# One kernel, two blocks: the bit search spread over more projection units, three selections ahead of attention, and a selection without its scaling step

## The chip, the cores and the metric

One core of one Trainium2 chip. The metric is the device time of one execution in microseconds (us). The data are float32; products that must be exact to float32 are made of three float32r matmuls (high and low parts).

## The reference, cut to what matters

The kernel computes two blocks. The first (two layers of a gated causal convolution and pooling) lies before the change. The second projects x with w_in and runs three mixers, of which the third selects keys:

```python
def dsa_attention(q, k, v, qi, ki, wi):            # second block, mixer C, per block of 128 queries
    topk = min(TOPK_MAX, s // 4)                   # 256
    idx_logits = einsum('bthd,bsd->bths', qiblk, ki)
    score = einsum('bth,bths->bts', wiblk * idx_scale, relu(idx_logits))
    score = where(allowed, score, -inf)            # chunk-causal
    _, sel = lax.top_k(score, topk)                # ties: the lower key first
    ...
    logits = q . k_sel * scale - slope * |qpos - sel|
    p = softmax(where(sel_ok, logits, -inf)); out = p . v_sel
```

Mixer A is a gated MLP over blocks of 128 positions with a layer norm, mixer B is differential attention (4 heads, two softmaxes a head). The three outputs go through w_out, a layer norm, an FFN and a second layer norm.

## The kernel before, in words

The engines run their own programs, written out by hand, and meet at semaphores. Queries are cut into 8 tiles of 128. Only tiles 2 to 7 have more than 256 keys and need a selection.

*Threshold by bits.* For tiles 2 to 7 the kernel finds the 256th largest score of each query as a bit pattern: 31 steps from the high bit down. In a step VectorE writes a candidate (`cand`, L1563), counts the keys at or above it for tiles 2, 4 and 7 (L1567, `COUNT_TILES`), while ScalarE counts for tiles 3, 5 and 6 with Sign and an accumulator (`bit_signs`, L972, `SIGN_TILES`); then VectorE sets or clears the bit (L1571, L1572). A step can't begin before the last is through. The scratch of these counts lies in the projection slots 12 and 13 (`S_SPARE`, `S_SPARE2`), which units 12 and 13 fill later. `sign_settle` (L1577 to L1591) removes the ambiguity that Sign leaves at equal scores.

*What runs beside it.* TensorE first makes eight chunks of V (L2235), then the units 2 to 13 of the projection (L2268, 48 matmuls each). Ahead of unit n+2 ScalarE rounds its weights (`unit_hi`, L961) once unit n is done, GpSimd forms the low part (`unit_lo`, L662), and ScalarE copies unit n out of PSUM (L1009, L1011, L1013). SP loads the raw weights. ScalarE's queue orders all of it: for unit n it holds `unit_hi(n + 2)`, the copy, then the bit steps of that unit. Before, there is one step behind each chunk of V (8), two behind each of units 2 to 11 (20), and the last three are ahead of the copy of unit 12 (`BITS_LAST`). VectorE puts mixer A's norm (`mixer_norm`, L1601 to L1608) behind step 9, its scale behind step 11, and its four output pieces (`mixer_out`, L1625, L1628) behind steps 20 to 23. The copy of unit 13 waits for `bits_done`, which VectorE signals behind the last step and ahead of `sign_settle`.

*Attention.* 48 items in order: for each query tile i (a round, i = 0 to 7) four of mixer B (it = 0 to 3) and two of mixer C. An item goes: logits by TensorE (L2337; for a selected tile of mixer C, L2333 adds `sel_bias` with a matmul by `one_id`), bias and minimum by VectorE (`biased`, L1675), exponential by ScalarE (L1024), for B the difference of the two by VectorE (`combine`, L1686 to L1689), transposes by TensorE (L2351), copies by ScalarE (L1034), product with V by TensorE (L2369). Logits run two items ahead. VectorE's queue for item k is `biased(k + 1)`, `combine(k)`, then a quarter of `select(i + 1, it)`, so the selection of tile i+1 lies in round i, over its four B items. In round 4 VectorE also has the variance and the scale of mixer B's norm.

*Selection* (`select`, L1647 to L1658), four steps: the scores get their sign back and the keys above the threshold are counted; the keys equal to it are marked and numbered by a running sum (L1652); those within the quota are kept; the kept and the larger ones become 0 and all others -2^100 in `sel_bias`.

Of the kernel before, what the change touches and what calls it, by code (L numbers as in the profile page):

```python
# [10 lines left out]
ALU = mybir.AluOpType  # L11
# [7 lines left out]
TT = T // P  # L19
# [40 lines left out]
MASKED = -(2.0 ** 100)  # L60
# [4 lines left out]
SEL0 = TOPK // P  # L65
N_TS = TT - SEL0
N_SEL = sum(i + 1 for i in range(SEL0, TT))
BITS = 31
SIGN_TILES = (3, 5, 6)
COUNT_TILES = (2, 4, 7)  # L70
BITS_IN_V = TT
BITS_LAST = 12


def column(i):
# [4 lines left out]
def sel_at(i):  # L80

    return P * sum(j + 1 for j in range(SEL0, i))
# [16 lines left out]
UNIT_SLOT = [S_AU, S_AU + 1] + [S_BQ + n for n in range(8)] + [S_CQ + n for n in range(4)]  # L99
MIX_AFTER = 6  # L100
ROUND_STEPS = 2.4


def pieces(n):
# [62 lines left out]
def build(nc, x, c, w_ada, b_ada, g_pre, w_in, w_conv, w_pool, pool_scale, w_out, g_post,  # L167
# [11 lines left out]
    with ExitStack() as ctx:  # L179
# [411 lines left out]
        def _(pool):  # L591
# [18 lines left out]
            for i, w in enumerate(WINDOWS):  # L610
                own.did(g.tensor_scalar(win_fix[:, i, :], iota_t[:], float(w), 1.0 / w, ALU.min, ALU.mult))
            own.did(g.iota(bit_no[:], pattern=[[-1, 32]], base=BITS - 1, channel_multiplier=0))
            own.did(g.tensor_copy(one_id[:], identity[:]))
            for b in range(CH // 2):
                for m in range(2):
                    own.did(g.memset(q_scale[64 * m:64 * m + 64, b:b + 1], CD ** -0.5 / slope(2 * b + m)))
# [95 lines left out]
        def _(act):  # L712
# [254 lines left out]
            def bit_signs(s_):  # L967

                act.wait_ge(cand_ready, s_ + 1)
                for i in SIGN_TILES:  # L970
                    q = column(i)
                    A(sign_out[i], score[:, sel_at(i):sel_at(i) + keys(i)], ACT.Sign,  # L972
                      bias=f32(cand[:, q:q + 1]), accum_out=cnt[:, q:q + 1]).then_inc(signs_done, 1)
# [5 lines left out]
            for t in range(TT):  # L979
                act.wait_ge(vc_done, TT + t + 1)  # L980
                o = bank[0][:, (t % 2) * HALF:(t % 2 + 1) * HALF]
                if t == 0:
                    act.wait_ge(x_kept, 32)
                A(av_nat[:, t, :], o[:, 0:A_W], ACT.Gelu_apprx_tanh).then_inc(vc_copied, 1)
                A(cv_nat[:, t, :], o[:, A_W:HALF], ACT.Copy).then_inc(vc_copied, 1)
                bit_signs(t)
            act.wait_ge(wsT_done, 1)
            A(wsT, bank[2][:, 0:AG * P].rearrange("p (g t) -> p g t", g=AG), ACT.Copy).then_inc(wsT_copied, 1)
            act.wait_ge(dist_iota, 1)
# [4 lines left out]
            for n in range(2, N_UNITS):  # L994
                unit_hi(n + 2)
                if n == MIX_AFTER - 2:
                    act.wait_ge(ln_var, 1)
                    A(ln_stat[:, 1], ln_stat[:, 1], ACT.Sqrt).then_inc(ln_rstd, 1)
                if n == N_UNITS - 3:
                    act.wait_ge(mix_ready, MIX_CHUNKS)  # L1000
                if n == N_UNITS - 1:
                    act.wait_ge(bits_done, 1)
                if n == BITS_LAST:
                    for s_ in range(BITS_IN_V + 2 * (n - 2), BITS):
                        bit_signs(s_)
                    act.wait_ge(signs_done, len(SIGN_TILES) * BITS)
                o = bank[1 - n % 2][:]
                if n < 6:
                    A(proj[:, UNIT_SLOT[n], :], o, ACT.Copy, scale=BQK ** -0.5 / slope(n - 2)).then_inc(p3_copied, 1)  # L1009
                elif 10 <= n < 12:  # L1010
                    A(proj[:, UNIT_SLOT[n], :], o, ACT.Copy, scale=q_scale[:, n - 10:n - 9]).then_inc(p3_copied, 1)  # L1011
                else:
                    A(proj[:, UNIT_SLOT[n], :], o, ACT.Copy).then_inc(p3_copied, 1)  # L1013
                if n < BITS_LAST:
                    for r in range(2):
                        bit_signs(BITS_IN_V + 2 * (n - 2) + r)

            def exps(item):

# [184 lines left out]
        def _(dve):  # L1204
# [331 lines left out]
            def tile(i):  # L1536
                return score[:, sel_at(i):sel_at(i) + keys(i)]
# [82 lines left out]
            def mixer_out(c_):  # L1620
# [6 lines left out]
                u_ = proj[:, S_AU + b, a * HALF:(a + 1) * HALF]  # L1627
                v.tensor_tensor(u_, t_, u_, ALU.mult).then_inc(mix_ready, 1)  # L1628

            for s_ in range(BITS):  # L1630
                bit_step(s_)
                if s_ == 9:
                    mixer_norm()
                if s_ == 11:
                    mixer_scale()
                if 20 <= s_ < 20 + MIX_CHUNKS:
                    mixer_out(s_ - 20)
            dve.sem_inc(bits_done, 1)
            sign_settle()
            own.did(v.tensor_tensor(thr_s[:], f32(thr[:]), sign[:], ALU.mult))  # L1640

            def select(i, step):

                q, n = column(i), keys(i)
                t1, eq = thr_s[:, q:q + 1], buf_b[:, 0:n]
                if step == 0:
                    own.did(v.tensor_scalar(tile(i), tile(i), sign[:, q:q + 1], None, ALU.mult))  # L1647
                    own.did(v.tensor_scalar(eq, tile(i), t1, 0.0, ALU.is_gt, ALU.add, accum_out=cnt[:, q:q + 1]))
                    own.did(v.tensor_scalar(cnt[:, q:q + 1], cnt[:, q:q + 1], -1.0, float(TOPK), ALU.mult, ALU.add))
                if step == 1:  # L1650
                    own.did(v.tensor_scalar(eq, tile(i), t1, None, ALU.is_equal))
                    own.did(v.tensor_tensor_scan(eq, eq, eq, 0.0, ALU.bypass, ALU.add))  # L1652
                if step == 2:
                    own.did(v.tensor_scalar(eq, eq, cnt[:, q:q + 1], None, ALU.is_le))
                    own.did(v.scalar_tensor_tensor(eq, tile(i), t1, eq, ALU.is_equal, ALU.mult))
                if step == 3:
                    own.did(v.scalar_tensor_tensor(eq, tile(i), t1, eq, ALU.is_gt, ALU.add))
                    v.tensor_scalar(sel_bias[:, sel_at(i):sel_at(i) + n], eq, -1.0, -MASKED, ALU.add, ALU.mult)\  # L1658
                        .then_inc(sel_done, 1)
                    dve.wait_ge(sel_done, i - SEL0 + 1)  # L1660

# [60 lines left out]
            def ob_scale(a):  # L1722
# [9 lines left out]
                    r4 = ss.unsqueeze(3).broadcast_to([P, TT // 2, BH, BV])  # L1732
                v.tensor_tensor(o4, o4, r4, ALU.mult).then_inc(ob_normed, 1)

            dve.wait_ge(dist_ready, 1)
            biased(0)
            for k in range(N_ITEMS):
                i, it = divmod(k, ITEMS)
                if k + 1 < N_ITEMS:
                    biased(k + 1)  # L1740
                if it < BH:
                    combine(k)
                if it < 4 and SEL0 <= i + 1 < TT:
                    select(i + 1, it)
                if k < MIX_CHUNKS:
                    b, a = divmod(k, 2)
                    dve.wait_ge(s_hi, SP_MIX + k + 1)
                    v.tensor_tensor(act_lo[:, b, a * HALF:(a + 1) * HALF],
                                    proj[:, S_AU + b, a * HALF:(a + 1) * HALF],
                                    f32(act_hi[:, b, a * HALF:(a + 1) * HALF]), ALU.subtract).then_inc(s_lo, 1)  # L1750
                if k == MIX_CHUNKS:
                    dve.wait_ge(pool_lo, N_UNITS + 2)
                    dve.sem_inc(lo_ready, N_UNITS + 2)
                if i and it == 0:
                    c_out(i - 1)
                if i and it == 3:
                    c_low(i - 1)
                if it == 5:
                    ob_squares(i)
                if k == 4 * ITEMS + 1:  # L1760
                    ob_variance(0)
                if k == 4 * ITEMS + 4:
                    ob_scale(0)
# [816 lines left out]
```

## Time and profile before

| | |
|---|---|
| runs, median | 2215.85 us (2213.18, 2215.85, 2215.92) |
| the profiled execution | 2213.1 us, span of its instructions 2211.3 us |
| mean granted clock of TensorE | 0.978 of full speed |
| busy, of the span | TensorE 95%, VectorE 50%, ScalarE 34%, GpSimd 9% |
| chunks of V with bit steps | about 937 to 981 us |
| projection units 2 to 13 | about 981 to 1117 us |
| attention, 48 items | about 1121 to 1349 us |

Times inside the execution count from the first instruction. The profile takes one execution; its time differs a little from the median of the runs. "Busy" of TensorE counts a matmul from start to modelled end, so what tells is where it waits. The granted clock has two levels, 1.0 (2.4 GHz) and 0.5 (1.2 GHz); a number in between is a stretch with both.

### The profile page before, as it was taken

The page shows a single profiled execution, that of the slowest core. Times are in us where ns is not written, and L with a number is a line of the kernel's source. Part 1 is how long each engine was busy: PE and PEld are TensorE (multiplying, and loading weights), DVE is VectorE, ACT ScalarE, POOL GpSimd, SP SyncE. Part 2 cuts the span into 40 slices and gives each one's busy share as a digit, 9 for nine tenths or more (in the row PEclk, how much of TensorE's full clock was granted, in tenths as well). Part 3 has the DMA queues.
Part 4 walks back from the last instruction along what each step waited for, and adds up shares of the span by engine and source line. Part 5 has one row for each costly group of instructions (what it writes and reads, how often), then busy time and mean ns, then how long its engine had stood idle before and what let it go on. Part 6 is the DMA issues. An engine that isn't in the chain of part 4 may idle for free.

```text
span 2211.3 us, 25871 instructions
## 1 busy us (share of the span) xinstructions
PE 2111.0 (95%) x9834; PEld 1695.2 (77%) x9834; DVE 1105.4 (50%) x1714; ACT 747.6 (34%) x1195; POOL 208.2 (9%) x171
## 2 busy tenths in 40 slices
PE   5999999999999999999978998999999999999996
PEld 4888888878888877688855667868788888888875
DVE  7744463663324473868778873573312222221236
ACT  3311124431112444655765653342111111111123
POOL 1000002300000330202200000310000000000005
PEclk7999999999999999999979999999999999999998
DMA  8433333222111422201200003221211111121122
GB/s 298 151 117 95 95 107 93 77 67 67 48 47 47 127 77 86 60 10 39 57 20 1 1 1 115 86 68 52 62 47 43 43 57 47 38 61 53 50 84 105
DMA packets 227500, 154.75 MB, mean 70 GB/s; under 512 B 6597, under 2 KB 215638, under 8 KB 227286
## 3 DMA queue, kind: packets, MB, share of 16 engines
q1 hardware_dynamic: 220800, 134.53, 20.0%
q0 software_dynamic: 4608, 16.78, 2.3%
q10 hardware_dynamic: 2006, 2.31, 0.3%
q8 instruction: 53, 0.87, 0.2%
q14 instruction: 33, 0.27, 0.0%
HBM read 145.21 MB, written 8.39 MB: 69 GB/s over the span
## 4 chain that ended last, share of the span: by engine, by line
PE 84%; DVE 9%; ACT 4%; issue 2%; POOL 1%; ACTq 0%; DMA 0%; DVEq 0%; POOLq 0%; SPq 0%
PE pair L2032 36%; PE pair L2049 19%; PE pair L2482 8%; PE pair L2268 5%; PE pair L2235 3%; PE pair L2090 3%; PE pair L2369 2%; PE pair L2337 2%; DVE act_region L1675 1%; PE pair L2351 1%; PE pair L2061 1%; PE pair L2256 1%; ACT proj L972 1%; DVE w_lo L1299 1%; PE pair L2102 1%
## 5 line engine op out<-in xcount | busy, mean ns | idle before, releaser
L1305 DVE TENSOR_TENSOR w_lo<-w_raw,w_hi 128x1024 fp32r<-128x1024 f32 x101 | 123.8, 1225 | 672.5 <-ACT w_hi L756 672.3
L756 ACT ACTIVATE w_hi<-w_raw 128x1024 fp32r<-128x1024 f32 x102 | 108.2, 1061 | 804.1 <-PE pair L2032 623.1
L2032 PE MATMUL pair<-act_hi,w_hi 128*128 128x512 f32 x1168 | 361.3, 391 | 1.8 <-ACT v_all L912 1.8
L2032 PE MATMUL pair<-act_lo,w_hi 128*128 128x512 f32 x1168 | 359.6, 389 | 0.0
L2032 PE MATMUL pair<-act_hi,w_lo 128*128 128x512 f32 x1168 | 359.6, 389 | 0.0
L2032 PEld LDWEIGHTS pair<-act_hi,w_hi 128*128 128x128 f32 x1168 | 218.9, 188 | 48.9 <-ACT v_all L912 2.2
L2032 PEld LDWEIGHTS pair<-act_hi,w_lo 128*128 128x128 f32 x1168 | 219.2, 188 | 45.7
L2032 PEld LDWEIGHTS pair<-act_lo,w_hi 128*128 128x128 f32 x1168 | 219.2, 188 | 45.6
L2049 PE MATMUL pair<-act_hi,w_hi 128*128 128x512 f32 x608 | 244.3, 402 | 3.7 <-DVE act_lo L1318 2.0
L2049 PE MATMUL pair<-act_hi,w_lo 128*128 128x512 f32 x608 | 238.4, 392 | 0.0
L2049 PE MATMUL pair<-act_lo,w_hi 128*128 128x512 f32 x608 | 238.0, 391 | 0.0
L1299 DVE TENSOR_TENSOR w_lo<-w_raw,w_hi 128x1024 fp32r<-128x1024 f32 x96 | 124.7, 1300 | 199.4 <-ACT w_hi L749 192.5
L749 ACT ACTIVATE w_hi<-w_raw 128x1024 fp32r<-128x1024 f32 x94 | 99.6, 1059 | 253.5 <-PE pair L2049 232.2
L2049 PEld LDWEIGHTS pair<-act_hi,w_hi 128*128 128x128 f32 x608 | 114.9, 189 | 31.3 <-issue 6.3
L2049 PEld LDWEIGHTS pair<-act_lo,w_hi 128*128 128x128 f32 x608 | 115.1, 189 | 25.5 <-issue 2.4
L2049 PEld LDWEIGHTS pair<-act_hi,w_lo 128*128 128x128 f32 x608 | 114.8, 189 | 24.5
L2369 PEld LDWEIGHTS pair<-v_all,act_region 128*128 128x128 f32 x576 | 72.4, 199 | 34.8 <-issue 18.4
L2369 PE MATMUL pair<-v_all,act_region 128*128 128x128 f32 (+1 forms) x576 | 81.4, 289 | 2.7 <-ACT act_region L1034 2.7
L2482 PE MATMUL pair<-f_hi,w_hi 128*128 128x512 f32 x256 | 79.1, 390 | 3.6 <-ACT w_hi L756 3.6
L2337 PE MATMUL pair<-proj 64*128 64x512 f32 (+3 forms) x288 | 71.1, 575 | 9.8 <-DVE neg_max L1675 6.6
L1024 ACT ACTIVATE act_region<-act_region,neg_max 128x128 f32<-128x128 f32 (+7 forms) x96 | 73.4, 768 | 19.6 <-DVE neg_max L1675 19.6
L2482 PE MATMUL pair<-f_hi,w_lo 128*128 128x512 f32 x256 | 78.8, 389 | 0.0
(390 smaller groups left out, 3178.0 us busy)
## 6 DMA issues: line engine op xcount, KB each, us to landing
w_raw<-w_in SPq DMA_DIRECT2D x76, 512.0 KB, 3.7
w_raw<-w_out SPq DMA_DIRECT2D x48, 512.0 KB, 3.9
w_raw<-w_gu SPq DMA_DIRECT2D x48, 512.0 KB, 3.7
w_raw<-w_down SPq DMA_DIRECT2D x32, 384.0 KB, 3.0
act_region<-w_ada SPq DMA_DIRECT2D x16, 512.0 KB, 13.5
sq<-w_ada POOLq DMA_DIRECT2D x16, 512.0 KB, 3.8
sq_sum<-w_ada POOLq DMA_DIRECT2D x16, 512.0 KB, 4.8
yT<-x SPq DMA_DIRECT2D x8, 512.0 KB, 7.1
```

Source lines behind the costliest of these rows:

```text
L749: A(w_hi[u % 2][:], w_raw[u % 2][:], ACT.Copy).then_inc(hi_ready, 1)
L756: A(w_hi[s_][:], w_raw[s_][:], ACT.Copy).then_inc(hi_ready, 1)
L1024: A(prob[item % 3][m][:, 0:n], prob[item % 3][m][:, 0:n], ACT.Exp, scale=-1.0, bias=neg_max[:, item % 3, m, n > HALF:(n > HALF) + 1], accu ...
L1299: v.tensor_tensor(w_lo[u % 2][:], w_raw[u % 2][:], f32(w_hi[u % 2][:]), ALU.subtract)\
L1305: v.tensor_tensor(w_lo[s_][:], w_raw[s_][:], f32(w_hi[s_][:]), ALU.subtract)\
L2032: i = mm(bank[pair][:, h * HALF:(h + 1) * HALF], w[slot][:, k, :], a[:, k, h * HALF:(h + 1) * HALF], start=(k == 0 and w is w_hi and a is ...
L2049: i_ = mm(o, w[u % 2][:, k, :], x_[:, k, tokens], start=(k == order[0] and w is w_hi and x_ is hi), stop=(k == order[-1] and w is w_lo))
L2090: i = mm(bank[pair][:, half(h)], w[slot][:, k, :], a[:, k, half(h)], start=(k == 0 and w is w_hi and a is act_hi), stop=(k == KT - 1 and w ...
L2268: i_ = mm(bank[pair][:, h * HALF:(h + 1) * HALF], w[u % 2][:, k, :], a[:, k, h * HALF:(h + 1) * HALF], start=(k == 0 and w is w_hi and a i ...
L2337: i_ = mm(bank[m][:, off:off + w], proj[at, q_, i * P:(i + 1) * P], proj[at, k_, a:a + w], start=not picked, stop=True)
L2369: i_ = mm(o, probT[g % 2][:, t * P:(t + 1) * P], w, start=(t == 0), stop=(t == i))
L2482: i_ = mm(bank[2 + r][:, half(h)], w[slot][:, k, :], x_[:, k, half(h)], start=(k == 0 and w is w_hi and x_ is f_hi), stop=(k == n - 1 and ...
```

## The change

The bit steps are dealt out anew: 1, 1, 1, 2, 1, 1, 1, 2 behind the eight chunks of V (10), and 2, 2, 3, 2, 3, 2, 3, 2, 2 behind units 2 to 10 (21). Unit 11 and the copy of unit 12 have none. The mixer's pieces keep their place by unit: norm behind the last step of unit 2, scale behind the last of unit 3, the four output pieces from the first step of unit 7 on (steps 22 to 25). `sign_settle` and the whole selections of tiles 2, 3 and 4 (`EARLY_SEL`) come between the last step and attention, and `bits_done` is signalled behind them. The selections of tiles 5, 6 and 7 lie in rounds 1, 2 and 3. In the selection the marks of equal keys are kept in a buffer of their own (`same`), so that two operations go: one comparison with the quota is joined to the product with the marks, and the last step writes 1 for a masked key and 0 for a kept one; the factor -2^100 moves into `one_id`.

```diff
-BITS_IN_V = TT
-BITS_LAST = 12
+BITS_IN_V = (1, 1, 1, 2, 1, 1, 1, 2)
+BITS_IN_UNIT = {2: 2, 3: 2, 4: 3, 5: 2, 6: 3, 7: 2, 8: 3, 9: 2, 10: 2}
+EARLY_SEL = (SEL0, SEL0 + 1, SEL0 + 2)
...
-            own.did(g.tensor_copy(one_id[:], identity[:]))
+            own.did(g.tensor_scalar(one_id[:], identity[:], MASKED, None, ALU.mult))
...
-                bit_signs(t)
+                for s_ in bits_in_v(t):
+                    bit_signs(s_)
...
-                if n == BITS_LAST:
-                    for s_ in range(BITS_IN_V + 2 * (n - 2), BITS):
-                        bit_signs(s_)
+                if n == 12:
                     act.wait_ge(signs_done, len(SIGN_TILES) * BITS)
...
-                if n < BITS_LAST:
-                    for r in range(2):
-                        bit_signs(BITS_IN_V + 2 * (n - 2) + r)
+                for s_ in bits_in_unit(n):
+                    bit_signs(s_)
...
+            out_at = bits_in_unit(MIX_AFTER + 1)[0]
             for s_ in range(BITS):
                 bit_step(s_)
-                if s_ == 9:
+                if s_ == bits_in_unit(2)[-1]:
                     mixer_norm()
-                if s_ == 11:
+                if s_ == bits_in_unit(3)[-1]:
                     mixer_scale()
-                if 20 <= s_ < 20 + MIX_CHUNKS:
-                    mixer_out(s_ - 20)
-            dve.sem_inc(bits_done, 1)
+                if out_at <= s_ < out_at + MIX_CHUNKS:
+                    mixer_out(s_ - out_at)
             sign_settle()
...
+                same = proj[:, S_SPARE2 if i in EARLY_SEL else S_AU, 0:n]
...
                 if step == 1:
-                    own.did(v.tensor_scalar(eq, tile(i), t1, None, ALU.is_equal))
-                    own.did(v.tensor_tensor_scan(eq, eq, eq, 0.0, ALU.bypass, ALU.add))
+                    own.did(v.tensor_scalar(same, tile(i), t1, None, ALU.is_equal))
+                    own.did(v.tensor_tensor_scan(eq, same, same, 0.0, ALU.bypass, ALU.add))
                 if step == 2:
-                    own.did(v.tensor_scalar(eq, eq, cnt[:, q:q + 1], None, ALU.is_le))
-                    own.did(v.scalar_tensor_tensor(eq, tile(i), t1, eq, ALU.is_equal, ALU.mult))
+                    own.did(v.scalar_tensor_tensor(eq, eq, cnt[:, q:q + 1], same, ALU.is_le, ALU.mult))
                 if step == 3:
-                    own.did(v.scalar_tensor_tensor(eq, tile(i), t1, eq, ALU.is_gt, ALU.add))
-                    v.tensor_scalar(sel_bias[:, sel_at(i):sel_at(i) + n], eq, -1.0, -MASKED, ALU.add, ALU.mult)\
+                    v.scalar_tensor_tensor(sel_bias[:, sel_at(i):sel_at(i) + n], tile(i), t1, eq, ALU.is_le, ALU.subtract)\
                         .then_inc(sel_done, 1)
...
+            for i in EARLY_SEL:
+                for step in range(4):
+                    select(i, step)
+            dve.sem_inc(bits_done, 1)
             dve.wait_ge(dist_ready, 1)
             biased(0)
...
-                if it < 4 and SEL0 <= i + 1 < TT:
-                    select(i + 1, it)
+                if it < 4 and i and i + len(EARLY_SEL) + 1 < TT:
+                    select(i + len(EARLY_SEL) + 1, it)
```

## Rows read from the trace of the kernel before

**Rows 1.** The page, busy time, share of the span and instructions of each engine.
```profile
PE 2111.0 (95%) x9834; PEld 1695.2 (77%) x9834; DVE 1105.4 (50%) x1714; ACT 747.6 (34%) x1195; POOL 208.2 (9%) x171
```

**Rows 2.** The chain of waits, 935 to 1215 us: start, duration (us), what.
```profile
937.39 43.53 PE pair L2235 x192
...
1037.42 0.95 ACT w_hi L961
1040.96 65.58 PE pair L2268 x288
```

**Rows 3.** The timeline of TensorE: start, duration (us); in brackets idle before and releaser.
```profile
1040.96 0.47 PE L2268 MATMUL pair<-act_hi,w_hi 128*128 128x512 f32 x1 [0.71 <-POOL w_lo L662]
...
1120.67 0.60 PE L2337 MATMUL pair<-proj 64*128 64x128 f32 x5 [3.27 <-ACT proj L1013]
...
1480.60 0.47 PE L2061 MATMUL pair<-act_hi,w_hi 128*128 128x512 f32 x1 [2.03 <-DVE act_lo L1808]
```

**Rows 4.** The timeline of VectorE, from the settling to the first item of attention.
```profile
1118.42 0.17 DVE L1577 TENSOR_SCALAR cand<-thr 128x3 f32<-128x3 f32 x1 [0.15 <-DVE thr L1572]
...
1124.27 0.29 DVE L1675 CUSTOM_DVE_ANT_0 act_region<-pair,buf_a 128x128 f32<-128x128 f32 x1
```

**Rows 5.** Waits of TensorE, 1196 to 1300 us: total us, times, longest us.
```profile
PE pair L2333 <- DVE neg_max L1675: 7.8, 4, 2.9
PE pair L2337 <- DVE neg_max L1675: 3.1, 6, 0.9
```

**Rows 6.** Busy time in stretches: length, each engine, granted clock (PEclk), DMA share.
```profile
1140.00:1144.00 4.00, 4.00 (x16) 2.37 (x15) 2.88 (x13) 2.15 (x9) 0.00 (x0) 0.50 0.00 0
1144.00:1148.00 4.00, 4.00 (x20) 2.52 (x20) 3.79 (x12) 2.13 (x7) 0.00 (x0) 0.67 0.02 4
...
1212.00:1215.00 3.00, 3.00 (x8) 0.84 (x8) 2.90 (x7) 1.72 (x4) 0.00 (x0) 0.52 0.00 0
...
1245.00:1248.00 3.00, 3.00 (x11) 1.35 (x10) 2.89 (x9) 1.95 (x4) 0.00 (x0) 0.60 0.00 0
...
1481.00:1484.00 3.00, 3.00 (x9) 2.38 (x8) 3.00 (x6) 1.66 (x3) 0.00 (x0) 0.52 0.58 172
```

**Rows 7.** The timeline of VectorE: two candidates in a row, and a piece of mixer_out.
```profile
1034.40 0.23 DVE L1563 TENSOR_SCALAR cand<-thr,bit_val 128x6 int32<-128x6 int32 x1
...
1038.02 0.23 DVE L1563 TENSOR_SCALAR cand<-thr,bit_val 128x6 int32<-128x6 int32 x1
...
1068.99 0.69 DVE L1628 TENSOR_TENSOR proj<-pair,proj 128x512 f32<-128x512 f32 x1
```

**Rows 8.** Lines of the selection: ns min/median/max over its six tiles (384 to 1024 keys).
```profile
L1647 DVE TENSOR_SCALAR score<-score,sign x6: 415/582/747, 1139.3 to 1269.3; 128x384 f32<-128x384 f32 x1, 128x512 f32<-128x512 f32 x1, 128x640 f32<-128x640 f32 x1, 128x768 f32<-128x768 f32 x1
...
L1648 DVE TENSOR_SCALAR_CACHE_REDUCE buf_b<-score,thr_s x6: 614/946/1279, 1139.8 to 1270.1; 128x384 f32<-128x384 f32 x1, 128x512 f32<-128x512 f32 x1, 128x640 f32<-128x640 f32 x1, 128x768 f32<-128x768 f32 x1
...
L1651 DVE TENSOR_SCALAR buf_b<-score,thr_s x6: 415/581/746, 1143.7 to 1276.2; 128x384 f32<-128x384 f32 x1, 128x512 f32<-128x512 f32 x1, 128x640 f32<-128x640 f32 x1, 128x768 f32<-128x768 f32 x1
...
L1652 DVE TENSOR_TENSOR_SCAN buf_b<-buf_b x6: 958/1625/2292, 1144.1 to 1277.0; 128x384 f32<-128x384 f32 x1, 128x512 f32<-128x512 f32 x1, 128x640 f32<-128x640 f32 x1, 128x768 f32<-128x768 f32 x1
...
L1655 DVE SCALAR_TENSOR_TENSOR buf_b<-score,thr_s,buf_b x6: 617/951/1283, 1147.1 to 1284.1; 128x384 f32<-128x384 f32 x1, 128x512 f32<-128x512 f32 x1, 128x640 f32<-128x640 f32 x1, 128x768 f32<-128x768 f32 x1
```

**Rows 9.** The timeline of ScalarE at the head of attention.
```profile
1119.61 1.01 ACT L1013 ACTIVATE proj<-pair 128x1024 f32<-128x1024 f32 x1
1120.64 1.28 ACT L1024 ACT_TABLE_LOAD   x1
1124.60 0.40 ACT L1024 ACTIVATE act_region<-act_region,neg_max 128x128 f32<-128x128 f32 x1 [2.68 <-DVE neg_max L1675]
```

**Rows 10.** The timelines of GpSimd and VectorE beside mixer_norm.
```profile
1004.32 3.90 POOL L662 TENSOR_TENSOR w_lo<-w_raw,w_hi 128x1024 fp32r<-128x1024 f32 x1 [8.39 <-ACT w_hi L961]
...
1006.00 3.30 DVE L1605 TENSOR_TENSOR proj<-v_all 128x1024 f32<-128x1024 f32 x1
...
1010.59 1.22 DVE L1605 TENSOR_TENSOR proj<-v_all 128x1024 f32<-128x1024 f32 x1
```

More of the change, by code:

```diff
@@ L70 @@
 COUNT_TILES = (2, 4, 7)
-BITS_IN_V = TT
-BITS_LAST = 12
+BITS_IN_V = (1, 1, 1, 2, 1, 1, 1, 2)
+BITS_IN_UNIT = {2: 2, 3: 2, 4: 3, 5: 2, 6: 3, 7: 2, 8: 3, 9: 2, 10: 2}
+assert sum(BITS_IN_V) + sum(BITS_IN_UNIT.values()) == BITS
+EARLY_SEL = (SEL0, SEL0 + 1, SEL0 + 2)
 def column(i):
@@ L101, with bits_in_v, bits_in_unit @@
 ROUND_STEPS = 2.4
+def bits_in_v(t):
+    return range(sum(BITS_IN_V[:t]), sum(BITS_IN_V[:t + 1]))
+def bits_in_unit(n):
+    at = sum(BITS_IN_V) + sum(k for n_, k in BITS_IN_UNIT.items() if n_ < n)
+    return range(at, at + BITS_IN_UNIT.get(n, 0))
 def pieces(n):
```

## The prediction, made before the changed kernel was run

> **What bounds the kernel now.** I read the page first: TensorE is busy 95% of the span [rows 1], so only a stretch where it waits, or where its clock is down, can give or cost time. The change touches two such stretches. The first is the projection units, 981 to 1117 us. The chain of waits, read there second, has one place that matters: ScalarE rounds unit 7's weights (L961) only when unit 4's bit steps have left its queue, GpSimd forms the low part, and TensorE starts unit 7, 0.71 us late [rows 2, 3]. From there TensorE runs six units without a stop in 65.58 us, 10.93 a unit [rows 2]. The second is attention. At its head TensorE idles 3.27 us before the first logits [rows 3]: ScalarE is still at the last three bit steps. VectorE then does the settling of the bits, and only at 1124.27 the first biased logits [rows 4]. Third, the waits of TensorE in 1196 to 1300 us, the rounds of query tiles 4 to 6: 7.8 + 3.1 = 10.9 us on VectorE's L1675 [rows 5], because the selection of the next tile stands between two items on VectorE. Last, the granted clock: 0.50 (1.2 GHz) from the head into 1144 us, and 0.52 and 0.60 behind two of those waits, at 1212 and 1245 us [rows 6].
>
> **The change, part by part.**
>
> *The spread of the bits.* A bit step takes 1038.02 - 1034.40 = 3.62 us where ScalarE and VectorE alternate [rows 7]. In the eight chunks of V, 5.44 us each by the matmuls (eight in the 43.5 us of L2235 in the chain [rows 2]), the two second steps fit: a chunk's copies may be late by a whole chunk, since the banks alternate. Units 2 and 3 keep two steps each, so the mixer's norm and scale come at the same moments as before. Unit 4 now has three. ScalarE's queue then holds one step more ahead of the rounding of unit 7: that moves from 1037.42 to 1041.04, GpSimd with it, and unit 7 starts at 1044.58 and not at 1040.96 [rows 2, 3, 7]. TensorE's idle time there grows from 0.71 to 4.3 us. **Cost +3.6 us**, fully on the path. Behind the moved rounding, SP's load of unit 9's weights, which waits for GpSimd's low part of unit 7, moves by the same 3.6 us and has most of a unit's 10.93 to spare; nothing else waits in GpSimd's queue.
>
> Behind an idle time like this the clock falls: after 2.03 us without a matmul at 1480.60 it was 0.52 for the next 3 us [rows 3, 6]. Three us at half rate lose 1.5; I take 1.6. By the Trainium skill (TensorE: Matmul & The Clock Gate, HAM oscillation) an idle gap that is long enough makes the array restart at half rate; the trace agrees with the row just named.
>
> Are later units late too? After unit 7's rounding at 1041.0, units 5 to 10 hold 2, 3, 2, 3, 2, 2 steps. A unit with k steps takes ScalarE 3.62 k plus about 0.9 for its rounding and copy (an estimate: rounding 0.95 and copy near 1.0, less the 0.9 in which it waits for the next candidate anyway). Four pieces of mixer_out, each two operations like the one of 0.69, sit between steps 22 to 26 [rows 7], some 4.3 us after overlaps. Unit 11's rounding comes at 1041.0 + 10 x 3.62 + 4 x 0.9 + 4.3 = 1085.1, its weights are ready 3.6 later (1037.42 to 1040.96 [rows 2]), at 1088.7. TensorE, at 1044.6 + 1.6 + 4 x 10.93 = 1089.9, does not wait; without the clock loss it would for 0.7. So unit 13 ends at 1117.4 + 3.6 + 1.6 = 1122.6.
>
> *The head of attention.* The last bit step ends at 1041.0 + 14 x 3.62 + 6 x 0.9 + 4.3 = 1101.4. The settling, 1118.42 to 1124.27, takes 5.85 us [rows 4] plus 0.7 ahead of it: 1108.0. Then three selections. A selection of 384 keys is [rows 8], without the two removed operations, 0.415 + 0.614 + 0.15 + 0.415 + 0.958 + 0.617 + 0.61 = 3.8 us, and each row grows linearly to its longest at 1024 keys: 4.6 at 512, 5.4 at 640. With 0.03 between instructions the three make 14.5 us, so bits_done comes at 1122.5. Who waits for it is ScalarE's copy of unit 13, and behind it the logits. That copy cannot start before unit 13's end and the rounding of unit 15 (0.95 [rows 2]): 1122.6 + 1.0 = 1123.6. So the selections have 1 us to spare. The copy leads to the logits in 1.06 us (1119.61 to 1120.67 [rows 3, 9]): 1124.7, to VectorE's first item some 0.5 later: 1125.2, against 1124.27. The exponential table's load, 1.28 us [rows 9], had lain in the wait for the settling; now it follows the copy and ends at about 1125.9, against a first exponential at 1124.60 [rows 9]. **The head is late by 1.3 us**, which contains the 3.6 + 1.6 above: what was won by taking settling out of the head pays for them. Bounds: 0 (no clock loss) to 3 (bits_done late by 2).
>
> The 2 us come from a row: with GpSimd at a low part that itself took 3.90 us, one squaring of the norm took 3.30 us, and its twin 1.22 without it [rows 10]. By the Trainium skill (SBUF — State Buffer, SBUF: two separate sides) a VectorE operation with two SBUF inputs and a GpSimd operation that reads SBUF lock each other out for a whole instruction. GpSimd's low part for unit 14 falls among the three selections, whose scans and scalar_tensor_tensors have two inputs; by this rule the head could be 1 us later than summed.
>
> *Rounds 1 to 3.* The selections there are now of tiles 5, 6, 7 and not 2, 3, 4: 384 keys more. That adds (0.332 + 0.665) x 0.6 = 0.6 us to the first step, (0.331 + 1.334) x 0.6 = 1.0 to the second [rows 8], and about nothing to the third and fourth, which lose an operation each (of the size of L1651's). VectorE sets the pace there, 3.79 busy of 4.00 us at 1144 to 1148, but had slack where the first step lies, 2.88 of 4.00 at 1140 to 1144 [rows 6]. I count the second step alone: **+3.0 us**; bounds 2 and 5.
>
> *Rounds 4 to 6.* The selections of tiles 5, 6, 7 go, 7 to 9 us of VectorE's work a round. Recoverable are the waits of 10.9 us [rows 5] and what was lost at half clock, about 1.5 us in each of two places [rows 6]: 13.9. Of this 0.7 stays, since the variance of round 4 still lies at its longest wait. **-13.2 us**; bounds -8 (if a wait for ScalarE takes the place of a part) and -14.
>
> *The rest.* One multiply in place of a copy on GpSimd at the start, when nothing waits; the matmul with one_id keeps its shape: 0.
>
> Sum: 1.3 + 3.0 - 13.2 = **-8.9 us**. The profiled execution took 2213.1 (span 2211.3), so 2204.2; it lies 2.7 under the median of the runs shown, near their lowest. Between the two bases I take 2205.5.
>
> **The rivals.**
>
> A. *The clock stays up at the head.* TensorE's idle time ahead of the logits shrinks from 3.27 [rows 3] to about 2 us, and the wait for the settling behind it is gone. Before, the clock was down up to 1144 us with TensorE busy 4.00 of 4.00 us [rows 6], so the items there were set by it. Kept up, it gives 3 us more: -12, 2202.5. Against it: the first items hold little work for TensorE. Chance 0.15.
>
> B. *The gain in rounds 4 to 6 is mostly handed to other waits, or bits_done is late.* -8 in place of -13.2, with a head of +2.5: -2.5, 2212. For it: ScalarE's turned copies and the c_out chain also stop TensorE. Against it: those waits are all on VectorE's L1675 [rows 5], which the selection delays. Chance 0.23.
>
> C. *The half clock lasts through round 2: slower.* TensorE was fully busy in 1140 to 1144 and the clock still stayed at 0.50 [rows 6], so being busy alone did not lift it; the longer selections thin its work out further. It rose inside 1144 to 1148. Beyond that each us at half rate costs up to 1 us more; I take 0.6, since TensorE also waits for VectorE there. To the end of round 2, some 25 us on, that is +15, net +6: 2220. It decides from about 15 us on. Against it: at 1212 and 1245 the clock was back in some 3 us. Chance 0.07.
>
> **How the numbers follow.** Forecast 0.55, A 0.15, B 0.23, C 0.07. A change of 0.2%, 4.4 us, is what a measurement of this kernel can tell from none. The forecast's own range is 2202 to 2209; with A's lower bounds and B the range is 2198 to 2213. Faster by over 0.2%: forecast, A and a small part of B, 0.75; within: the rest of B, 0.18; slower: C, 0.07.
>
> **What would show it.** Right: unit 7's first matmul 3.6 us later behind 4.3 us of idle; a granted clock near 0.5 just after; bits_done ahead of ScalarE's rounding for unit 15; TensorE's waits on L1675 in rounds 4 to 6 near 1 us in total and no clock dip there; scans of 768 to 1024 keys in rounds 1 to 3 with TensorE waits a us longer. Wrong: a copy of unit 13 that waits for the selections, a clock that is down beyond 1150, or rounds 4 to 6 as long as before.

## The result, and the profile after

The changed kernel takes 2211.98 us (median of 20 runs, 2205.22 to 2215.25) against 2214.75 for the kernel before (20 runs, 2212.16 to 2217.93): ratio 0.9985, 95% interval 0.9978 to 0.9991. The medians are 2.8 us apart; the ratio, 0.15%, is clear of zero, but less than the 0.2% from which the prediction counts a change. The forecast was 2205.5. The profiled execution took 2210.43 us (span 2208.6) against 2213.1 (span 2211.3).

The page of the changed kernel, its line of the engines (before: [rows 1]), shows next to nothing: 0.2 us more of TensorE.

```profile
PE 2111.2 (96%) x9834; PEld 1696.4 (77%) x9834; DVE 1105.4 (50%) x1702; ACT 747.4 (34%) x1195; POOL 209.0 (9%) x171
```

Three marks cut attention: the first difference of mixer B (`combine`, now L1699) in each round. Before they lie at 1126.0, 1199.9 (round 4) and 1306.9 us (round 7); after at 1132.1, 1209.5 and 1303.9.

| stretch | forecast | measured, profiled executions |
|---|---|---|
| up to the first difference | +1.3 | +6.1 |
| rounds 0 to 3 | +3.0 | 77.4 - 73.9 = +3.5 |
| rounds 4 to 6 | -13.2 | 94.4 - 107.0 = -12.6 |
| sum | -8.9 | -3.0 |

One term of three is off, by 4.8 us. The timeline of TensorE, changed kernel, at unit 7 and at the first logits (before: [rows 3]):

```profile
1044.72 0.67 PE L2282 MATMUL pair<-act_hi,w_hi 128*128 128x512 f32 x1 [4.34 <-POOL w_lo L675]
...
1129.48 0.58 PE L2351 MATMUL pair<-proj 64*128 64x128 f32 x2 [6.28 <-ACT proj L1025]
```

Unit 7 is as late as forecast (1044.58, 4.3 us of idle time). The first logits are not: 1129.48 against a forecast of 1124.7. ScalarE's timeline, changed kernel (before: [rows 9]), says who made them wait:

```profile
1123.24 1.06 ACT L974 ACTIVATE w_hi<-w_raw 128x1024 fp32r<-128x1024 f32 x1 [8.90 <-PE pair L2282]
1128.40 1.02 ACT L1025 ACTIVATE proj<-pair 128x1024 f32<-128x1024 f32 x1 [4.11 <-DVEq L1748]
1129.45 1.28 ACT L1035 ACT_TABLE_LOAD   x1
1130.77 0.40 ACT L1035 ACTIVATE act_region<-act_region,neg_max 128x128 f32<-128x128 f32 x1
```

Unit 13 ended at 1123.2 (forecast 1122.6) and the rounding behind it at 1124.3. The copy of unit 13 then waited 4.11 us for VectorE's `bits_done` (L1748), which comes behind the three selections. VectorE's timeline, changed kernel, from the bit search into the third selection:

```profile
1072.48 1.52 DVE L1574 TENSOR_SCALAR cand<-thr,bit_val 128x6 int32<-128x6 int32 x1
...
1103.65 0.17 DVE L1588 TENSOR_SCALAR cand<-thr 128x3 f32<-128x3 f32 x1
...
1109.50 0.42 DVE L1659 TENSOR_SCALAR score<-score,sign 128x384 f32<-128x384 f32 x1
...
1113.57 2.61 DVE L1659 TENSOR_SCALAR score<-score,sign 128x512 f32<-128x512 f32 x1
...
1117.19 0.49 DVE L1663 TENSOR_SCALAR proj<-score,thr_s 128x512 f32<-128x512 f32 x1
...
1124.36 3.03 DVE L1666 SCALAR_TENSOR_TENSOR buf_b<-buf_b,cnt,proj 128x640 f32<-128x640 f32 x1
1127.43 0.88 DVE L1668 SCALAR_TENSOR_TENSOR sel_bias<-score,thr_s,buf_b 128x640 fp32r<-128x640 f32 x1
```

and GpSimd's, the same kernel, at the same times:

```profile
1071.57 2.40 POOL L675 TENSOR_TENSOR w_lo<-w_raw,w_hi 128x1024 fp32r<-128x1024 f32 x1 [7.05 <-ACT w_hi L974]
...
1113.50 2.39 POOL L675 TENSOR_TENSOR w_lo<-w_raw,w_hi 128x1024 fp32r<-128x1024 f32 x1 [7.00 <-ACT w_hi L974]
1124.38 2.34 POOL L675 TENSOR_TENSOR w_lo<-w_raw,w_hi 128x1024 fp32r<-128x1024 f32 x1 [8.48 <-ACT w_hi L974]
```

Three times a VectorE operation lies over a low part of GpSimd and is 1.3 to 2.15 us too long: a candidate that takes 0.23 [rows 7] takes 1.52; a 128x512 operation whose like takes 0.49 takes 2.61; a 128x640 one of the kind that takes 0.88 takes 3.03. Sum: 1.3 + 2.1 + 2.15 = 5.6 us. The selections end at 1128.31; the forecast was 1122.5.

TensorE's waits, changed kernel, 1196 to 1300 us (before: [rows 5]; total us, times, longest):

```profile
PE pair L2351 <- DVE neg_max L1685: 1.5, 3, 0.8
...
PE pair L2347 <- DVE neg_max L1685: 0.5, 1, 0.5
```

10.9 us have become 2.0. The stretches that answer to [rows 6] (clock ahead of the last two numbers):

```profile
1044.00:1046.00 2.00, 1.28 (x3) 1.07 (x4) 0.84 (x3) 1.69 (x4) 0.58 (x1) 0.71 0.11 15
1046.00:1048.00 2.00, 2.00 (x6) 1.56 (x5) 1.90 (x7) 1.45 (x3) 0.00 (x0) 0.50 0.85 247
1048.00:1050.00 2.00, 2.00 (x9) 1.60 (x9) 1.66 (x5) 2.00 (x5) 0.00 (x0) 0.94 0.02 4
1140.00:1144.00 4.00, 3.54 (x15) 1.97 (x12) 1.50 (x6) 2.93 (x12) 0.00 (x0) 0.50 0.00 0
1144.00:1148.00 4.00, 3.54 (x14) 2.18 (x14) 3.44 (x13) 1.53 (x6) 0.00 (x0) 0.50 0.01 4
1154.00:1158.00 4.00, 4.00 (x16) 2.34 (x16) 3.86 (x11) 2.14 (x7) 0.00 (x0) 0.57 0.02 4
1212.00:1215.00 3.00, 2.17 (x17) 1.38 (x16) 2.40 (x11) 0.89 (x2) 0.00 (x0) 1.00 0.00 0
1245.00:1248.00 3.00, 3.00 (x25) 2.55 (x25) 2.86 (x8) 1.42 (x5) 0.00 (x0) 1.00 0.00 0
```

Behind unit 7's stall the clock is down for about 3 us, as forecast. In rounds 4 and 5 the two dips are gone. At the head it is at 0.50 up to about 1150 us, and down once more at 1154 to 1158; the last section comes back to that second dip.

### The profile page after: what moved, and what is told of

Same layout as the page of the kernel before. It is cut to its first block, busy times and chain, and to the rows that moved or that the text cites. A ratio compares the mean times of both kernels' runs of the same rounds, so it can differ in the third digit from the quotient of the medians.

```text
span 2208.6 us, 25852 instructions
## 1 busy us (share of the span) xinstructions
PE 2111.2 (96%) x9834; PEld 1696.4 (77%) x9834; DVE 1105.4 (50%) x1702; ACT 747.4 (34%) x1195; POOL 209.0 (9%) x171
## 4 chain that ended last, share of the span: by engine, by line
PE 83%; DVE 9%; ACT 5%; issue 2%; POOL 0%; ACTq 0%; DMA 0%; DVEq 0%; POOLq 0%; SPq 0%
PE pair L2046 36%; PE pair L2063 19%; PE pair L2496 8%; PE pair L2249 3%; PE pair L2104 3%; PE pair L2383 3%; PE pair L2351 2%; ACT proj L985 2%; PE pair L2282 2%; PE pair L2365 1%; PE pair L2075 1%; PE pair L2270 1%; DVE w_lo L1310 1%; DVE act_region L1685 1%; PE pair L2116 1%
## 5 line engine op out<-in xcount | busy, mean ns | idle before, releaser
L2063 PEld LDWEIGHTS pair<-act_hi,w_hi 128*128 128x128 f32 x608 | 115.0, 189 | 31.6 <-issue 6.4
L2496 PE MATMUL pair<-f_lo,w_hi 128*128 128x512 f32 x256 | 78.8, 389 | 0.0
```

The source lines that it names most:

```text
L2063: i_ = mm(o, w[u % 2][:, k, :], x_[:, k, tokens], start=(k == order[0] and w is w_hi and x_ is hi), stop=(k == order[-1] and w is w_lo))
L2496: i_ = mm(bank[2 + r][:, half(h)], w[slot][:, k, :], x_[:, k, half(h)], start=(k == 0 and w is w_hi and x_ is f_hi), stop=(k == n - 1 and ...
```

## The experiments

Executions differ by up to 2.5 us before the change even begins: GpSimd's first low part of a projection unit starts between 991.55 and 994.08 us in these profiles. So the marks below are counted from that instruction of each profile (before 993.45, after 993.57). "Head" is the first difference of round 0, then the start of round 4 and of round 7. Each ratio is against the kernel before, on the same chip.

| kernel | early | edits to the change | ratio (95%) | runs | head | round 4 | round 7 |
|---|---|---|---|---|---|---|---|
| before | - | | | | 132.5 | 206.4 | 313.4 |
| the change | 3 | | 0.9985 (0.9978-0.9991) | 20 | 138.6 | 215.9 | 310.3 |
| e1_lo_late | 3 | low parts late | 0.9985 (0.9974-0.9996) | 12 | 134.3 | 216.0 | 310.4 |
| e2_no_stall | 3 | no third step | 0.9985 (0.9976-0.9994) | 11 | 137.9 | 215.3 | 309.7 |
| e3_both | 3 | both | 0.9969 (0.9958-0.9981) | 6 | 134.2 | 212.0 | 306.4 |
| e5_warm_head | 3 | both, matmuls added | 0.9973 (0.9962-0.9985) | 7 | 134.3 | 216.0 | 310.4 |
| e4_spread_only | 0 | | 0.9973 (0.9961-0.9985) | 6 | 134.3 | 205.4 | 309.1 |
| e8_none_early | 0 | both | 0.9975 (0.9966-0.9983) | 12 | 131.5 | 202.7 | 311.0 |
| e9_two_alone | 2 | | 0.9970 (0.9957-0.9982) | 6 | 134.3 | 209.2 | 308.5 |
| e6_two_early | 2 | both | 0.9961 (0.9949-0.9973) | 6 | 131.5 | 206.4 | 305.6 |
| e10_two_again | 2 | both | 0.9966 (0.9954-0.9978) | 6 | 131.5 | 206.4 | 305.6 |
| e7_short_select | - | before, with the shorter selection alone | 0.9986 (0.9975-0.9998) | 12 | 132.5 | 203.6 | 310.3 |

**e1_lo_late.** GpSimd makes the low parts of units 14 and 15 in round 7, where nothing of the selections is left. All else as in the change.

```diff
-            for n in range(5, N_UNITS + 2):
+            for n in range(5, N_UNITS):
+                unit_lo(n)
+            pool.wait_ge(pv_done, group(7 * ITEMS, 0))
+            for n in range(N_UNITS, N_UNITS + 2):
                 unit_lo(n)
...
-                if k == MIX_CHUNKS:
+                if k == 7 * ITEMS + 4:
                     dve.wait_ge(pool_lo, N_UNITS + 2)
```

> The changed kernel, but GpSimd forms the low parts of the weights of units 14 and 15 (needed only behind attention) in round 7 of attention, and not while VectorE settles and selects. Theory 1 (VectorE and GpSimd lock each other out: L1659 took 2.61 us where its shape takes 0.49, L1666 3.03 where its shape takes 0.88): both are short again, bits_done comes 4.3 us earlier, the copy of unit 13 starts about 4.1 us earlier (then ScalarE's rounding bounds it), and the time falls by 4 us against the changed kernel, to about 7 us under the kernel before. Theory 2 (three selections are too long for the place in any case): the two instructions are short, but the copy moves by less than 1.5 us. Theory 3 (the head is bound by the late end of unit 13): no change.

VectorE's timeline of this kernel has the two long operations at their own length again, and TensorE's first logits wait 2.06 us and not 6.28:

```profile
1113.15 0.49 DVE L1662 TENSOR_SCALAR score<-score,sign 128x512 f32<-128x512 f32 x1
...
1121.82 0.88 DVE L1669 SCALAR_TENSOR_TENSOR buf_b<-buf_b,cnt,proj 128x640 f32<-128x640 f32 x1
```

```profile
1124.85 0.38 PE L2354 MATMUL pair<-proj 64*128 64x128 f32 x2 [2.06 <-ACT proj L1028]
```

The head is 138.6 - 134.3 = 4.3 us earlier, what the two lock-outs cost, and ScalarE's copy of unit 13 waits for VectorE no more. (The candidate of the bit search is still 1.52 us long here, as in every run with the new deal of the bits.) But the ratio is that of the change, and in the profile the 4.3 us are gone by round 4. The windows of this kernel in rounds 1 and 2, and those of the change, show where:

```profile
1152.00:1158.00 6.00, 5.44 (x21) 3.46 (x20) 3.96 (x12) 3.46 (x12) 0.00 (x0) 0.50 0.00 0
1158.00:1164.00 6.00, 5.43 (x21) 3.40 (x20) 3.86 (x11) 2.91 (x10) 0.00 (x0) 0.50 0.00 0
1164.00:1170.00 6.00, 6.00 (x25) 3.98 (x22) 4.03 (x11) 1.79 (x5) 0.00 (x0) 0.50 0.00 0
```

```profile
1158.00:1164.00 6.00, 4.79 (x34) 3.33 (x32) 4.58 (x17) 4.93 (x15) 0.00 (x0) 1.00 0.00 0
1164.00:1170.00 6.00, 4.85 (x32) 2.90 (x28) 5.76 (x15) 3.11 (x10) 0.00 (x0) 1.00 0.00 0
```

At half clock TensorE does 21 matmuls in 6 us where it does 34 at the full one. From the first difference to the start of round 3 this kernel needs 56.6 us and the change 52.3, so 4.3 us are given back.

**e2_no_stall.** The third step of unit 4 goes to unit 9.

```diff
-BITS_IN_UNIT = {2: 2, 3: 2, 4: 3, 5: 2, 6: 3, 7: 2, 8: 3, 9: 2, 10: 2}
+BITS_IN_UNIT = {2: 2, 3: 2, 4: 2, 5: 2, 6: 3, 7: 2, 8: 3, 9: 3, 10: 2}
```

> The changed kernel with the third bit step of unit 4 moved to unit 9 (units 2 to 10 hold 2, 2, 2, 2, 3, 2, 3, 3, 2). The idle time of 4.3 us ahead of unit 7 and the half clock behind it go, unit 13 ends 3 to 4 us earlier (1119 to 1120 us). Theory 1 (the selections with their two lock-outs decide when the copy of unit 13 starts, not TensorE): TensorE waits longer ahead of the first logits, and the time is within 1 us of the changed kernel. Theory 3 (the idle time ahead of unit 7 is what the change lost): 4 to 5 us faster than the changed kernel.

Unit 7's stall is gone (1.71 us appear at unit 11 instead), and TensorE waits the more ahead of the logits, on its timeline:

```profile
1128.81 0.58 PE L2351 MATMUL pair<-proj 64*128 64x128 f32 x2 [8.39 <-ACT proj L1025]
```

The low parts of units 14 and 15 come 2.8 us earlier and fall on other operations: L1663 takes 2.57 us at 384 keys and 2.05 at 640, though it takes 0.49 at 512, and the two operations that were long in the change are short. So the delay goes with GpSimd's low part and not with a place in the selection. The head moves by 0.7 us, the ratio not at all. In the change as it stands unit 7's stall costs next to nothing: VectorE and ScalarE are the path from the bit search to the copy of unit 13, and TensorE has time to lose.

**e3_both.** Both edits together.

> Both edits: low parts of units 14 and 15 in round 7, and no third step in unit 4. Theory 1: bits_done at about 1124 us is now alone what the copy waits for, so within 1 us of the first experiment, 7 us under the kernel before. Theory 3: the two gains add, 11 us under the kernel before.

6.5 us below before, with the same head as e1 (134.2). ScalarE's copy of unit 13 still waits 2.56 us for `bits_done`:

```profile
1119.59 1.06 ACT L977 ACTIVATE w_hi<-w_raw 128x1024 fp32r<-128x1024 f32 x1 [8.90 <-PE pair L2285]
1123.21 1.02 ACT L1028 ACTIVATE proj<-pair 128x1024 f32<-128x1024 f32 x1 [2.56 <-DVEq L1751]
```

So three selections are too many even without the two lock-outs, once unit 13 is no longer late. The first lock-out, 1.3 us on the candidate, is still in these 2.56 us; that the other 1.3 would remain without it is worked out, not run. The head equals that of e1 by coincidence: in e1 the end of unit 13 sets it, here the selections do. From the head on the two kernels are the same program, and in the profiles they differ in rounds 1 and 2 alone, 4.0 us, with the clock: e1 is at 0.50 in 1152 to 1158 (above), this kernel at 0.96.

```profile
1152.00:1158.00 6.00, 4.76 (x30) 2.86 (x29) 4.57 (x17) 4.56 (x14) 0.00 (x0) 0.96 0.01 3
```

**e4_spread_only.** The new deal of the bits and the shorter selection, none ahead of attention.

```diff
-EARLY_SEL = (SEL0, SEL0 + 1, SEL0 + 2)
+EARLY_SEL = ()
...
-                if it < 4 and i and i + len(EARLY_SEL) + 1 < TT:
+                if it < 4 and SEL0 <= i + 1 < TT:
```

> The changed kernel without early selections: bit steps spread as in the change and the shorter selection, but the selections in rounds 1 to 6 as in the kernel before (tile i+1 in round i). The idle time ahead of unit 7 stays. Theory 1: bits_done and the settling are over by 1110 us, the copy of unit 13 starts as soon as ScalarE has rounded unit 15's weights, at 1124 us, the first combine is 2 us later than in the kernel before and not 6; rounds 4 to 6 keep most of their waits on L1685 (8 of 10.9 us), and the time is 1 to 3 us under the kernel before. If the early selections are what costs and gives nothing: as fast as the changed kernel or faster.

5.7 us below before, and 2.7 us below the change by the two ratios, whose intervals overlap a little: as dealt, the three early selections at least gain nothing. TensorE's waits of this kernel, 1185 to 1305 us, are what the early selections take away:

```profile
PE pair L2347 <- DVE neg_max L1685: 7.3, 3, 2.9
PE pair L2351 <- DVE neg_max L1685: 2.0, 4, 0.9
```

**e5_warm_head.** e3 with 20 matmuls of 128x512, whose result nobody reads, behind unit 13, to keep TensorE busy up to the logits.

```diff
+            for r in range(20):
+                mm(bank[2][:, half(r % 2)], act_hi[:, 2, 0:P], act_hi[:, 2, half(0)],
+                   start=True, stop=True)
             pe.wait_ge(p3_copied, N_UNITS)
```

> The third experiment with 20 matmuls of 128x512 added behind unit 13, whose results nothing reads (4.5 us, in the 4.73 us in which TensorE waits for the copy of unit 13). Theory 4 (what the head loses besides VectorE's time is the half clock that follows TensorE's idle time and lasts to round 1 or 2, for a length that changes from run to run): the clock stays at 1.00 into the first items, the items at the end of round 0 and in round 1 are shorter, the time is 2 to 4 us under the third experiment and its runs lie closer together. Rival (the first rounds hold too little work for TensorE, so the clock falls there whatever went before): the clock falls inside round 0 and the time is within 1 us of the third experiment.

The wait ahead of the logits is filled and the clock stays at 1.00 up to 1128 us, but not through round 0. Windows of this kernel:

```profile
1126.00:1128.00 2.00, 0.75 (x5) 0.44 (x5) 1.37 (x6) 2.00 (x7) 0.00 (x0) 1.00 0.00 0
1128.00:1130.00 2.00, 1.42 (x5) 1.01 (x7) 1.53 (x7) 1.52 (x8) 0.00 (x0) 0.54 0.00 0
...
1150.00:1165.00 15.00, 13.87 (x51) 8.84 (x51) 8.92 (x27) 6.98 (x24) 0.00 (x0) 0.50 0.00 1
```

The items of round 0 give TensorE 0.75 us of work in 2, and the clock falls on them by itself. The ratio is not below e3's: even with TensorE kept busy up to the logits, rival A of the prediction does not come about.

**e6_two_early** and **e10_two_again.** Both edits of e3, and two selections ahead of attention; tiles 4 to 7 lie in rounds 1 to 4. The second is the same kernel on another chip.

```diff
-EARLY_SEL = (SEL0, SEL0 + 1, SEL0 + 2)
+EARLY_SEL = (SEL0, SEL0 + 1)
```

> The third experiment with two selections ahead of attention (tiles 2 and 3) and those of tiles 4 to 7 in rounds 1 to 4. Theory 1: bits_done comes at about 1118 us, so the copy of unit 13 waits for TensorE and ScalarE alone, 3 us earlier than in the third experiment; round 4 gets back a selection of 7 us, of which 3 to 4 us show as waits and half clock of TensorE; rounds 1 to 3 lose 1.5 us less. Sum: 0 to 2 us under the third experiment. If the position ahead of attention were free up to three selections: 4 us slower than the third experiment.

> The kernel with two early selections, GpSimd's last low parts in round 7 and no third step in unit 4, once more, on the same chip as the last: the ratio to before was 0.9961 [0.9949, 0.9973] from 6 runs. If that was the structure, it comes out at 0.996 to 0.9975 again; if it was a lucky length of the half clock in rounds 0 to 2, it comes out near the 0.997 to 0.9985 of the other variants, and its profile has the clock at half past 1145.

8.6 and 7.5 us below before by the ratios, the lowest of all. The copy of unit 13 waits for nothing, ScalarE's timeline of the second:

```profile
1120.97 1.06 ACT L977 ACTIVATE w_hi<-w_raw 128x1024 fp32r<-128x1024 f32 x1 [8.91 <-PE pair L2285]
1121.94 1.01 ACT L1028 ACTIVATE proj<-pair 128x1024 f32<-128x1024 f32 x1
```

The price is a wait of TensorE in round 4, for tile 7's selection, on its timeline:

```profile
1212.87 0.79 PE L2350 MATMUL pair<-sel_bias,one_id 128*128 128x512 f32 x1 [3.60 <-DVE neg_max L1688]
```

Against e3 the head gains 2.7 us and rounds 0 to 3 gain 77.7 - 74.9 = 2.8, and rounds 4 to 6 take back 99.2 - 94.4 = 4.8: in the profiles two early selections in place of three are worth 0.7 us at round 7, and the intervals of e3, e6 and e10 overlap.

**e9_two_alone.** The change with two early selections and no other edit.

> The changed kernel with one edit: two selections (tiles 2 and 3) ahead of attention and not three, so tiles 4 to 7 lie in rounds 1 to 4; GpSimd's low parts and the deal of the bits stay as in the change. Theory 1 (the end of the selections alone makes the head late): the selections end by 1109.5 + 3.8 + 4.6 + 2.1 for one lock-out = 1120.0, ahead of the end of unit 13 and of ScalarE's rounding at 1124.3, so the copy of unit 13 waits for the rounding only, the first difference of mixer B comes at 1128.0 as in the kernel without early selections (1132.1 in the changed kernel), and the time is 4 us below the changed kernel, less about 1.5 for a wait in round 4: some 6 us under before, ratio 0.997. Rival (the half clock gives back what the head wins, as it did where only GpSimd's low parts were moved): head as theory 1 says, ratio still 0.9985, with the clock at half past 1160. Rival (the unit with three steps matters now that the selections do not): the first difference comes 3 to 5 us later than the 1123.1 of the kernel with two early selections and both repairs.

6.6 us below before. One lock-out of 2.1 us is still there, but the selections end at 1119.0, well ahead of ScalarE's rounding, and the lock-out costs nothing. The head is now 134.3, set by unit 7: against e10 the third step in unit 4 costs 134.3 - 131.5 = 2.8 us. (e10 has the low parts late too, but in neither kernel does the copy of unit 13 wait for VectorE.) Theory 1 and the last rival both hold: each of the two paths costs only where the other doesn't.

**e7_short_select.** The kernel before with the selection of the change, in its old place.

> The kernel before with the shorter selection alone (two operations of 0.36 to 0.75 us less for each of six tiles, 6.7 us of VectorE in all). If VectorE sets the pace in rounds 1 to 3 and the waits of rounds 4 to 6 lie behind the second step of the selection, which keeps its length: 2 to 4 us under the kernel before. If all of VectorE's time counted: 6 to 7 us.

2.7 us below before by the medians of one chip, nearly all of it in rounds 0 to 3 (71.1 against 73.9 us). The interval, 0.9975 to 0.9998, only just leaves out 1.

**e8_none_early.** e4 with both edits.

> The fourth experiment (no early selections, short selection, spread bits) with the low parts of units 14 and 15 in round 7 and no third step in unit 4. Settling is over at 1109 us and unit 13 ends at 1119 to 1120 us, so the head comes 3 to 4 us earlier than in the fourth experiment, and the rounds are the same: 9 us under the kernel before. If the early selections earn what they take from rounds 4 to 6: slower than the third experiment.

The head is 131.5, 2.7 us before e4's, and the ratios don't show it (0.9975 and 0.9973). In the profiled execution, the slowest of its 12, rounds 4 to 6 took 108.3 us against e4's 103.7, with nearly the same program there. The clock goes with it: round 4 took 33.2 us at a mean granted clock of 0.95 and round 6 took 40.1 at 0.91, in e4 31.6 and 37.1 with the clock at 1.00 in both. The order of the two is open.

## Why the prediction was wrong

*What holds.* The base, what bounds the kernel and the two stretches were the right ones. Unit 7's first matmul was forecast for 1044.58 behind 4.3 us and came at 1044.72 behind 4.34; the clock loss behind it and unit 13's end (1122.6 forecast, 1123.2 measured) hold. Rounds 1 to 3: +3.0 forecast, +3.5 measured with round 0, in part by luck: the forecast had no loss of the clock there, and the change has two new dips, 0.57 in 1154 to 1158 and 0.63 and 0.52 in 1174 to 1178. Against e4 the larger tiles cost 77.4 - 71.2 = 6.2 us with these dips, and the shorter selection gives 2.8 back (e7). Rounds 4 to 6: -13.2 forecast, -12.6 measured, waits from 10.9 to 2.0 us and two clock dips gone; but the same selections in their old place took 103.7 to 108.3 us there in four profiles (before 107.0, e4, e7, e8), so that agreement is good to some 3 us only. The exponential table's load behind the copy came as said.

*The step that failed* is "**The head is late by 1.3 us**", measured +6.1, and in it "the selections have 1 us to spare". They were 4 us late: two signs of being wrong that the prediction names came, the copy of unit 13 that waits for the selections (4.11 us) and a clock that is down beyond 1150. The durations of the single operations were right: the three selections without the lock-outs took 18.8 - 4.25 = 14.6 us, forecast 14.5. What was not in the sum is that GpSimd's low parts fall on them. The prediction named this lock, from [rows 10], put one hit of 2 us into the bounds and took none into the sum. Three came. The first, 1.3 us, is on a candidate of the bit search, which has none in the kernel before and was not looked for. The second, 2.1 us, is the one named: unit 14's low part at 1113.50. These 3.4 us push the third selection, forecast to end at 1122.5, over unit 15's low part at 1124.38, and that is the third, 2.15 us. 1122.5 + 5.6 = 1128.1, measured 1128.31. The bounds of the head, 0 to 3, missed it too. The prediction also took only operations with two inputs to be open to the lock. By the Trainium skill (SBUF — State Buffer, SBUF: two separate sides) a VectorE operation in a mode that takes both ports, too, is shut out by a GpSimd operation that started first. The trace agrees, with a 128x512 TENSOR_SCALAR of one input (0.49 us alone) at 2.61, which starts 0.07 us behind GpSimd's low part and ends 0.29 us behind its end. The third case doesn't show that order: there VectorE's operation starts at 1124.36 and GpSimd's at 1124.38, and VectorE's is still the one that takes 3.03 us. e1 shows the cause: the two low parts moved, both operations fall back to 0.49 and 0.88 us, and the head moves by 4.3 us. The 1.3 us of the candidate stayed in every run with the new deal of the bits.

*"Cost +3.6 us, fully on the path"* was wrong for the change as it ran, since the late selections covered it (e2: 0.7 us at the head, the same ratio), and right where they don't (e9 against e10: 2.8 us). The 3.6 + 1.6 us of the forecast are 2.8 there, since without the third step in unit 4 TensorE stalls 1.7 us at unit 11 and 0.6 at unit 12.

*The rivals.* B, "the gain is mostly handed to other waits, or bits_done is late", is what happened, by its second half: -2.5 forecast, -2.8 measured; its first half did not (-12.6 in rounds 4 to 6). That its number fits is luck: it had +2.5 for the head, measured +6.1, and -8 for rounds 4 to 6. A did not come: the clock is at 0.50 through round 0 of the change, and with the added matmuls of e5 it still fell at 1128. C was given 0.07: in the change the clock is at 1.00 in 1158 to 1170 us, so it did not decide, but something like it is real. In e1 and e5 the clock rose at about 1146 us, fell again before 1151 and stayed at half until 1168 to 1170, with TensorE up to 6.00 of 6.00 us busy, and that ate 4 us.

*What stays open* is why the second spell of half clock ends after about 3 us in one execution and after about 20 in another with the same head (e3 against e1, e5). Single runs of the change lie between 2205.2 and 2215.3 us, and much of that goes with the clock: the seven with a mean granted clock of 0.974 have a median of 2214.5 us, the five at 0.975 one of 2212.1, the three at 0.978 and 0.979 lie at 2205.2 to 2210.3. Of e1's runs the five at 0.974 have a median of 2211.4 and the two at 0.975 one of 2209.6. So at an equal granted clock e1 is 2 to 3 us below the change, on few runs: the lock-outs cost time in the runs too, which the equal ratios hide. A profile is one draw of the clock, so the 3.5 us between e1 and e3 may be partly this; their intervals overlap.

## What to carry to other kernels

Before work of VectorE is moved or packed closer, lay GpSimd's operations over its new place: a low part of 2.4 us cost the VectorE operation beside it up to 2.15 us here, and a chain with 1 us to spare can't take that. When two paths meet at one instruction, cost each against the other; here two selections moved ahead gave 0.9970 and three 0.9985, with intervals that just overlap. And count marks from a point ahead of the change, since whole executions shift by 2 us.

## What the runs showed that was not expected

Not every VectorE operation is held up. In the changed kernel GpSimd is at a low part in 1087.7 to 1090.1 us, and the counts there (TENSOR_SCALAR_CACHE_REDUCE) keep their length; this is its VectorE timeline:

```profile
1088.09 0.88 DVE L1578 TENSOR_SCALAR_CACHE_REDUCE proj<-score,cand 128x640 f32<-128x640 f32 x1
...
1088.89 1.28 DVE L1578 TENSOR_SCALAR_CACHE_REDUCE buf_b<-score,cand 128x1024 f32<-128x1024 f32 x1
```

That is why the bit search ran beside GpSimd in the kernel before without a loss: only its counts lay over low parts. A candidate of 128x6, 0.23 us long, lost 1.3 us when it came to lie over one. The held and the free kind, both with one tensor as input, differ in speed: by [rows 8] 640 keys more add 332 ns to L1647, whose kind was held, and 665 ns to the count L1648. That this is what decides is a guess.

The other surprise is the clock. In all twelve profiles the half rate of the head ends between 1142 and 1151 us. The five kernels with three early selections (the change, e1, e2, e3, e5) then fall back to it, and no other does by 1170 us. Just ahead of that second fall TensorE waits 1.60 to 1.81 us in round 1 for a difference of VectorE, which there has the scan of tile 5 in front of it; with two early selections it is the smaller tile 4, the wait is 1.13 us in e10, and the clock stays at 1.00. TensorE's wait in the change with VectorE's scan under it, then the wait in e1 and in e10, from the timelines:

```profile
1153.97 0.66 PE L2365 MATMUL pair<-identity,act_region 128*128 128x128 f32 x2 [1.69 <-DVE act_region L1699]
...
1150.49 1.76 DVE L1664 TENSOR_TENSOR_SCAN buf_b<-proj 128x768 f32<-128x768 f32 x1
...
1149.66 0.50 PE L2368 MATMUL pair<-identity,act_region 128*128 128x128 f32 x2 [1.67 <-DVE act_region L1702]
...
1147.12 0.44 PE L2368 MATMUL pair<-identity,act_region 128*128 128x128 f32 x2 [1.13 <-DVE act_region L1702]
```

and the windows of e1 around its fall:

```profile
1148.00:1150.00 2.00, 0.34 (x2) 0.20 (x2) 1.93 (x8) 1.09 (x4) 0.00 (x0) 0.98 0.00 0
1150.00:1152.00 2.00, 2.00 (x8) 1.27 (x8) 1.89 (x8) 1.63 (x6) 0.00 (x0) 0.50 0.00 0
```

So the third early selection has a price in round 1 that the prediction did not count. The second spell lasts about 3 us in the change, e2 and e3 and about 20 in e1 and e5, where TensorE's records are full at half rate (6.00 of 6.00 us in 1164 to 1170 of e1) and the clock does not rise in that stretch. That the wait brings the fall is read from these profiles and was not tried by an edit of its own; what decides the length is open.
